# Hybrid attention block on 8 cores: the products with values and the combining step move behind the projection job of their tick, their VectorE halves a tick later

### What is the reference?

```python
h = rms_norm(x, g_norm_mix[l]) * (1.0 + scale_a) + shift_a
qa, ka, va, qb, kb, vb, f_logit = jnp.split(h @ w_in[l], split_idx, axis=-1)
log_f = jax.nn.log_sigmoid(f_logit + b_forget[l])
ya = swa_sink_attention(qa, ka, va, sinks[l], slopes)   # window of two chunks of 64, 8 heads, 2 kv heads
yb = forgetting_attention(qb, kb, vb, log_f)            # causal over all keys, 8 heads
...
# forgetting_attention, one block of 128 queries:
s = jnp.einsum('bqhd,bshd->bhqs', qb, k) * ATTN_SCALE + (Fq - Fk)     # F = cumsum(log_f)
p = jax.nn.softmax(jnp.where(key_pos <= q_pos, s, NEG_INF), axis=-1)
out = jnp.einsum('bhqs,bshd->bqhd', p, v)
```

### What was edited?

On TensorE a tick was: combining, gates, row broadcast, products, transposes, scores, job. It becomes: gates, row broadcast, transposes, scores, job, products, combining. On VectorE the sum of `p_o` and the update of `y` were in the tick of their products and combining; they come at the head of the next tick, behind `ev`. Two items carry what one did: `C` is now TensorE's combining alone, `Y` is VectorE's update. The number of ticks grows by one.

```diff
-        NT = max(max(c_at), len(self.dense) - 1) + 2
+        NT = max(max(c_at), len(self.dense) - 1) + 3
...
         for k in range(NT):
             if 0 < k <= len(self.dense):
                 out.append(("ev", k - 1))
-            out += [("C", u) for u in c_at.get(k, [])]
+            out += [("R", self.pieces[q][0]) for q in p_at.get(k - 1, []) if q + 1 == self.first_piece[self.pieces[q][0] + 1]]
+            out += [("Y", u) for u in c_at.get(k - 1, [])]
             out += [("G", at_[k]) for at_ in [self.gates_at] if k in at_]
             out += [("L", at_[k]) for at_ in [self.late_sum_at] if k in at_]
             out += [("rt", at_[k]) for at_ in [self.rt_at] if k in at_]
-            out += [("P", q) for q in p_at.get(k, [])]
             out += [("T", q) for q in t_at.get(k, [])]
             out += [("S", u) for u in range(self.NU) if at[u] == k]
             if k < len(self.dense):
                 out.append(("job", k))
-            out += [("R", self.pieces[q][0]) for q in p_at.get(k, []) if q + 1 == self.first_piece[self.pieces[q][0] + 1]]
+            out += [("P", q) for q in p_at.get(k, [])]
+            out += [("C", u) for u in c_at.get(k, [])]
             out += [("split", q) for q in t_at.get(k, [])]
...
                 elif item[0] == "R":
                     add_parts(item[1])
-                elif item[0] == "C":
+                elif item[0] == "Y":
                     output(item[1])
```

### Where does the old version spend its time?

How to read it: one execution, slowest core, us unless ns; L and a number is a source line. 1 busy time by engine, 2 the same in 40 slices (tenths; PEclk the granted TensorE clock), 3 DMA queues, 4 the chain that set the end, 5 groups by cost and what they waited for, 6 DMA issues and landing times. The chain is left out here.

```text
span 696.9 us, 10013 instructions; the slowest of 8 cores (682.2 to 696.9 us)
## 1 busy us (share of the span) xinstructions
PE 598.9 (86%) x3717; PEld 539.7 (77%) x3717; DVE 432.8 (62%) x829; ACT 322.0 (46%) x593; POOL 206.7 (30%) x85
## 2 busy tenths in 40 slices
PE   1548985797889989999999999559799999999995
PEld 1448885686779678988897888447799999998884
DVE  0883489743575988557875866685655555456324
ACT  4036666584474455645544323383334444363321
POOL 2005143238386752567456444000000000000000
PEclk9759898899899899999999999758999999999998
DMA  8977946516968287433654290089235553457301
GB/s 242 329 255 240 334 141 193 153 61 183 294 218 265 86 216 254 152 122 88 204 175 157 92 310 39 0 286 308 101 113 180 184 196 122 144 210 254 138 1 60
DMA packets 46393, 123.74 MB, mean 178 GB/s; under 512 B 3678, under 2 KB 23558, under 8 KB 45194
## 3 DMA queue, kind: packets, MB, share of 16 engines
q1 hardware_dynamic: 46346, 123.11, 55.1%
HBM read 121.98 MB, written 1.11 MB: 177 GB/s over the span
## 5 line engine op out<-in xcount | busy, mean ns | idle before, releaser
L605 POOL TENSOR_TENSOR w_lo<-w_raw,w_hi 128x1024 fp32r<-128x1024 f32 (+1 forms) x42 | 105.7, 2528 | 202.6 <-ACT w_hi L876 202.6
L1606 DVE TENSOR_TENSOR o_lo<-o_raw,o_hi 128x3072 fp32r<-128x3072 f32 (+2 forms) x24 | 74.1, 3089 | 43.0 <-ACT o_hi L1516 43.0
L85 PE MATMUL o_bank<-o_hi,in_t_hi 128*128 128x384 f32 (+1 forms) x256 | 84.8, 331 | 3.2 <-DVE in_t_lo L1655 3.2
L85 PE MATMUL p_acc<-h_halves,w_hi 128*128 128x256 f32 (+1 forms) x232 | 82.0, 354 | 4.8 <-POOL w_lo L605 2.7
L85 PE MATMUL p_acc<-w_hi,h_halves 128*128 128x264 f32 (+2 forms) x272 | 82.8, 304 | 2.6 <-DVE q_b L1232 2.6
L87 PE MATMUL o_bank<-o_hi,in_t_lo 128*128 128x384 f32 (+1 forms) x256 | 83.0, 324 | 0.0
L86 PE MATMUL o_bank<-o_lo,in_t_hi 128*128 128x384 f32 (+1 forms) x256 | 82.8, 324 | 0.0
L86 PE MATMUL p_acc<-w_lo,h_halves 128*128 128x264 f32 (+2 forms) x272 | 79.5, 292 | 0.0
L87 PE MATMUL p_acc<-w_hi,h_halves 128*128 128x264 f32 (+2 forms) x272 | 79.0, 291 | 0.0
L86 PE MATMUL p_acc<-h_halves,w_hi 128*128 128x256 f32 (+1 forms) x232 | 78.5, 338 | 0.0
L87 PE MATMUL p_acc<-h_halves,w_lo 128*128 128x256 f32 (+1 forms) x232 | 78.2, 337 | 0.0
(11 more groups left out here) (185 smaller groups left out, 1299.9 us busy)
## 6 DMA issues: line engine op xcount, KB each, us to landing
o_raw<-in_w_gate_up SPq DMA_DIRECT2D x12, 1536.0 KB, 7.6
w_raw<-in_w_pan SPq DMA_DIRECT2D x34, 512.0 KB, 5.2
tokens<-in_w_ada SPq DMA_DIRECT2D x32, 512.0 KB, 6.1
bias<-nf_rows SPq DMA_DIRECT2D x24, 512.0 KB, 7.5
o_raw<-in_w_down SPq DMA_DIRECT2D x7, 1536.0 KB, 8.6
x_half<-in_x_half SPq DMA_DIRECT2D x9, 1024.0 KB, 7.9
ada<-in_w_ada SPq DMA_DIRECT2D x16, 512.0 KB, 14.5
tokens<-in_x_tok SPq DMA_DIRECT2D x16, 512.0 KB, 8.7
```

What stands on the lines that cost most here:

```text
L85: nc.tensor.matmul(out, a_hi, b_hi, start=first, stop=False)
L605: nc.gpsimd.tensor_tensor(w_lo[:, slot, :, 0:w], raw_part(n), f32(w_hi[:, slot, :, 0:w]), ALU.subtract)\
L1606: nc.vector.tensor_sub(lo, whole, hi).then_inc(w_lo, 1)
```

### How fast was the old version?

| what | value |
|---|---|
| time, median of 3 runs | 704.24 us (702.85 to 710.06) |
| profiled execution, its own time | 698.67 us |
| span of its slowest core (core 1) | 696.9 us |
| TensorE matmul busy | 598.9 us, 86% |
| VectorE busy | 432.8 us, 62% |
| ScalarE busy | 322.0 us, 46% |
| GpSimd busy | 206.7 us, 30% |
| 75 to 160 us: TensorE, VectorE busy | 69.00, 61.15 of 85 us |
| 160 to 240 us: TensorE, VectorE busy | 70.70, 50.47 of 80 us |
| 240 to 320 us: TensorE, VectorE busy | 75.29, 59.39 of 80 us |
| 320 to 400 us: TensorE, VectorE busy | 77.73, 60.02 of 80 us |
| one step of the late modulation sum on VectorE, 128x1024, mean of 32 | 2.065 us |

### What did the forecast say?

The prediction took TensorE to bound the kernel where the change acts, losing time only to waits for VectorE. It summed 7 + 2 + 1 - 3 = 7 us, from 704.2 to 697.5 us, range 688 to 706.

### What happened to the run time?

Change in run time: -0.54%.

The changed kernel takes 700.98 us (median of 20 runs) beside 703.23 us for the kernel before (20 runs). The ratio is 0.9946, 95% interval 0.992 to 0.9972: 3.8 us faster, with 2.0 to 5.6 us in the interval. In some executions the cores of one die show a lower granted clock and the time is longer; every ratio in this document leaves these out on both sides. The 3.8 us lean on four executions of the kernel before at 707.8 to 710.1 us; without them and the longest of all, 724.36 us, its mean is 702.9 us, 2.5 us above the 700.4 us of the 15 executions of the changed kernel that the ratio uses. The forecast was 7 us. The outcome, 0.54% faster, falls under "within 1%", which had a chance of 0.40, and not under "faster by over 1%", which had 0.46.

A forecast was written before the change was run, and what follows sets the result against it.

The forecast's parts named there:

- TensorE's waits at the moved places: TensorE's waits before the window part's combining (11.4 us) and before later products and combining (12.2, 5.6, 1.7 us), about 31 us together.
- the gain lies in the forgetting units and hardly in the window units: Gain expected: 7 of 12.2 us and 2 of 5.6 us at later products and combining, 1 of 11.4 us in the window part.
- the window part 1 us: Window part: every product needs the sum of the tick before and VectorE is dense, so 1 of the 11.4 us is won.
- a product would no longer wait for VectorE's split of the probabilities: Later products: the split is needed by the end of the tick's job, 3 us later, covering the longest wait of 2.7 us.
- a unit's first product for the sum of the bank: With one bank p_o, a unit's first product needs the sum of the unit before, so first pieces are only partly freed.
- The size of the gain at the products: Later products and combining: 7 of the 12.2 us of waits won, and 2 of the 5.6 us without a named cause.
- some 4.5 us: VectorE work up to the sum's end: two logits, any late modulation step, eviction, the sum itself; about what the job gives.
- The 3 us taken off for waits that come back elsewhere: TensorE arriving early partly waits again, for accumulator banks or transposes: say 3 us lost.
- The way to a slower kernel: Window part: VectorE's sums and updates queue behind the next halves' normalisation, products and jobs wait, 709 us; slower had chance 0.14.
- The last step of the arithmetic: Whole kernel: the summed gain of 7 us taken from 704.2 us, given as 697.5 us.

### Why was the prediction right in direction, and where its sum missed?

The change gained 3.8 us of the 7 us forecast, or 2.5 us if four executions of the kernel before at 707.8 to 710.1 us are left out. The main cause of what is missing: the sum that frees the one accumulator bank of the products stands on VectorE behind a late modulation step (one step of a sum for later stages, with a tile that a transfer brings). With only those steps moved behind the sum the kernel took 692.2 us, by the ratio of 0.9872 9.0 us below the kernel before.

**That TensorE's waits at the moved places are what the change can win.** Borne out. The number of instructions is the same, these waits got shorter, and the time fell by 3.8 us (ratio 0.9946, 0.992 to 0.9972).

**That the gain lies in the forgetting units and hardly in the window units.** Borne out as far as the intervals go. With the new order for forgetting units alone the ratio was 0.9966 (0.9951 to 0.998), for window units alone 1.0004 (0.9977 to 1.0031). The forecast gave the window part 1 us, since there every product needs the sum of the unit before, as the combining did. With window units alone the wait moved from the combining to the product, 11.2 to 9.6 us, and all of TensorE's waits in that part fell by 0.6 us, from 16.4 to 15.8 us.

**That a product would no longer wait for VectorE's split of the probabilities, but a unit's first product for the sum of the bank.** Right: after the change no product waits for the split, which had been 12.2 us on core 1 (11.5 us on the mean of the cores), and 12.6 us on the mean of the cores are waits on the sum.

**The size of the gain at the products: 7 of the 12.2 us of waits on the split, and 2 of the 5.6 us whose cause the trace doesn't name.** This is the step that failed. The waits at products and combinings of forgetting units fell from 18.7 to 15.6 us on the mean of the cores, by 3.1 us and not by 9; with the new order for forgetting units alone they fell to 15.4 us. The forecast priced what stands ahead of the sum on VectorE at some 4.5 us, with a late modulation step at its mean busy time of 2.065 us. But that step also waits for its transfer. Between 183 and 191 us VectorE stood idle for 8.40 us for one such transfer, with the finished products' sum queued behind it, and TensorE lost 7.71 us; before the change it lost 1.71 us at that place. The Trainium skill says in "Perfetto Trace Analysis", section "Tensor Engine Instruction (MATMUL, LD_WEIGHTS)", that VectorE's execution queue is strictly in order; the trace agrees, the sum ran 10.2 us after the products it adds up had ended.

That this is the main cause of the shortfall is shown by moving nothing but those late steps, from in front of the next tick's eviction and sum to behind them. The kernel then took 692.2 us beside 701.89 us, a ratio of 0.9872 (0.9846 to 0.9897) where the change alone has 0.9946, 5.2 us more (2.6 us either way), and the products' waits on the sum fell from 12.6 to 1.6 us. The same move in the kernel before gave 1.0018 (0.9955 to 1.0081), no gain in two executions, so those 5 us belong to the change and were held back by one engine's order, though by that wide interval up to 3.2 us for the move alone isn't excluded. With the late steps cut to an eighth of their width in both kernels, which leaves out seven eighths of those sums, the change still gained 4.3 us (689.57 beside 693.84 us): its gain isn't made of the steps' length.

At the place of the long wait a second engine was late, which the forecast left out too: ScalarE's exponentials for the next transposes stood behind its wait of 9.65 us for GpSimd, which had waited for another transfer. With the late steps moved, TensorE passed the products there and then waited 4.15 us ahead of those transposes; from 160 to 455 us 6.1 of the 11.0 us won at the products came back ahead of transposes.

**The 3 us taken off for waits that come back elsewhere.** Near in amount, and that is partly luck, since nothing was summed for it. On the four cores whose clock was not lowered (0, 1, 6 and 7) the waits ahead of the transposes rose from 2.1 to 3.9 us, and all others between 75 and 455 us, at neither products nor combinings, from 6.9 to 7.6 us, 2.5 us together. The clock was left out. After the wait of 7.71 us the granted clock was 0.63, 0.50 and 0.59 in three slices of 4 us, mostly its 1.2 GHz level, where the kernel before had 1.00, the 2.4 GHz level, in all three; but the kernel before had 0.50 and 0.87 in two slices from 176 us, where the changed one had 1.00. The half-clock time, twice (1 - granted clock) times the length, summed over slices, rose from 14.9 us (mean of the cores) to 24.7 us (the four cores) between 160 and 320 us, and fell from 15.8 to 8.9 us between 320 and 455 us. Half of the net difference, some 1.5 us, is my estimate of what the clock took. With the late steps moved it was 9.8 and 20.5 us in the two stretches, as much in all as before. The Trainium skill says in "TensorE: Matmul & The Clock Gate", section "What's actually happening", that throttled is the default and activity releases it; the trace agrees, the level fell while TensorE had nothing to do. What the clock costs wasn't isolated by a run.

**The way to a slower kernel, window products queueing behind the normalisation.** It didn't happen: with window units alone in the new order the three waits were 1.2, 4.4 and 3.9 us, where the combining had waited 1.8, 4.5 and 5.2 us, and the ratio was 1.0004.

**The last step of the arithmetic.** 704.2 us less 7 us is 697.2 us, and the forecast says 697.5 us; the 0.3 us change nothing in the outcome.

Left open: whether the one bank could be got round. One sum per head would let a first product go on without the last head's sum, but VectorE would then read one half of the bank while TensorE writes the other. The Trainium skill says in "PSUM — Partial Sum Buffer", section "PSUM bank collisions raise a hardware error", that such accesses collide even at disjoint columns; no run here shows it. A kernel with one sum per head was written, with nothing in it that keeps the two apart, and there is no time for it.

### What carries over to other kernels?

When work moves behind a long job so that it needs its input later, list everything else it needs: the wait that ended last goes, and the next one, here the release of a single accumulator, takes its place. Price what stands in front of that release on its engine by the idle time for transfers too, not by busy time; a step that may wait for a transfer belongs behind everything that another engine is waiting for. Then look at the next engine that waits for a transfer: here ScalarE's late exponentials held back the transposes once VectorE was out of the way. And add up a cost of the clock over the whole stretch: the slices behind the long wait had 0.50 to 0.63 where the kernel before had 1.00, but the half-clock time from 160 to 455 us was 33.6 beside 30.7 us.

### What did the runs show that was not expected?

- Moving late steps whose result no product or combining needs was worth 5.2 us (0.9946 to 0.9872), 2.6 us either way, beside 3.8 us for the change itself; before the change the same move showed no gain (1.0018, 0.9955 to 1.0081).
- One VectorE step of 128x1024 took 1.27 to 5.67 us in the trace of the kernel before. One of 5.65 us (231.31 to 236.96 us) ran beside a GpSimd operation of 4.59 us on 128x2048 elements that began at 231.28 us; that one slows the other wasn't tested. Leaving out seven eighths of every such step gave 12.0 us with the change and 7.9 us without, where I had expected 9 and 7 us at most.
